# Attention and pooling computed turned, the pool map folded into the branch weights, and the PSUM banks divided anew, in a hybrid attention and expert block

## The chip, the core and the metric

The kernel runs on one core of one Trainium2 chip. The metric is the device time of one execution in microseconds. Everything is float32.

## The reference, cut to what matters

```python
h = rmsnorm(x, norm1_g)                                   # x: 1024 tokens x 1024
q, k, v, u = split(h @ w_in, [512, 640, 768])             # 8 query heads of 64, 2 kv heads, u: 512
# windowed attention: 128 queries against 3 blocks of 128 keys, -slope*|distance|, a sink logit per head
logits = q.k * 64**-0.5 - slopes * dist ;  invalid -> -1e30
probs  = softmax(concat([logits, sink]))[..., :-1]
A = probs @ v                                             # 1024 x 512
# pooling: 4 groups of 128 channels, windows 2, 4, 8, 16
mixed = mean over the window of u - u
P = (mixed[group] @ pool_w[group]) * pool_scale           # 1024 x 512
y = sigmoid(gate_A(h)) * (A @ w_branch[0]) + sigmoid(gate_B(h)) * (P @ w_branch[1])
x = x + y @ w_out
h2 = rmsnorm(x, norm2_g)
# experts: 8 heads; scores of 2 x 128 keys per head, top 16 of each, top 16 of the 256 sums, softmax
act = gelu(u_table[idx] . h2) * gate ;  x = x + sum(act * v_table[idx])      # 16384 experts
out = rmsnorm(x, norm_final_g)
```

## The kernel before, in words

There are three stages. The **projection stage** (lines 225 to 440) takes eight tiles of 128 tokens, multiplies with `w_in`, stores q, k (turned), v and u to scratch in HBM, folds the expert query weights with the keys, and clears the expert gates' table (eight stores of 4 MB). It is one block of the program, closed by a barrier of all engines.

The **mixing loop** runs ten passes, i = 0 to 9. Pass i does attention, pooling and gates for tile i, the branch products, output product and second norm for tile i-1, and the expert scores for tile i-2. Each engine has its own list in a fixed order:

- TensorE: turn h2 (i-2), logits and pooling (i), score 0, four branch products, score 1, gate quarter 2, `weigh` (turn the probabilities, multiply with v), gate 3, score 2, turn `merged`, gate 0, two output products, score 3, gate 1, `finish`.
- VectorE: `attend` (scale and bias the logits, maximum, and the subtraction that gives `mixed`), and in between 96 numbered routing steps (24 for each of 4 chunks: searching the 16 best of the scores, and adding up repeated experts, `add_same`). The evictions of the branch, gate and output banks stand at fixed step numbers: gate 2 at step 52, `weigh` at 66, gate 3 at 72, gate 0 at 80, output at 85 and 89. Steps 18, 42, 66 and 90 make the shifted scores whose exponential ScalarE takes (`weigh_experts`), and ScalarE takes them in order too: the third one before it copies the turned `merged` (`mT`) out of PSUM.
- SyncE: the loads. A stream of 2 MB weight pieces goes through three buffers in the order in which TensorE uses them; `logit_inputs` loads the next tile's q, k and bias, then v and u, and SyncE stands still until the buffers are free.
- GpSimd: 512 scatters of 128 expert gates each for the first four tiles (the dense half), two tiles' heads interleaved, and later 512 gathers of expert rows for the other four (the sparse half).

PSUM has eight banks. Before: `a_dve` (logits, pooling, attention, pool map) 2, `a_act` (turned probabilities and the like) 2, `b_dve` (branch, gate, output) 2, `turns` (h2, scores, merged) 2. A `Ring` hands the banks out in order: `claim` waits until the bank's former content is evicted.

The **expert stage** computes the dense half as products over all 16384 experts, in 32 groups (`expert_u`, gelu, `gate_experts`, `expert_v`, `add_dense`), and the sparse half on VectorE from gathered rows. The tables of gates that the scatter fills are loaded (`load_gate_rows`) once all scatters have landed. The last four chunks of routing, on VectorE, lie at its start, and the first gating (`gate_experts`) is queued behind their ninth step.

## Time and profile before

| | |
|---|---|
| Runs | 2991.66, 2991.93, 3002.26 us, median 2991.93 |
| The profiled execution | 2992.01 us, its span 2990.1 us, mean granted TensorE clock 0.972 |
| TensorE busy | 2815.3 us (94%) |
| VectorE busy | 2259.8 us (76%) |
| ScalarE busy | 516.7 us (17%) |
| GpSimd busy | 1357.5 us (45%) |
| HBM traffic | 1004.73 MB, 336 GB/s over the span |

The span goes from the first to the last instruction; all positions below are microseconds from its start. PE is TensorE, PEld its weight load, DVE VectorE, ACT ScalarE, POOL GpSimd, SPq the queue of SyncE's transfers. One float32 product appears as two records. Times of one engine are busy times; what an engine waited for stands in brackets behind a row.

### The profile page before, as it was taken

What the parts mean: (1) busy time and instruction counts of PE and PEld (TensorE: products, weight loads), DVE (VectorE), ACT (ScalarE), POOL (GpSimd) and SP (SyncE); (2) the same over time, 40 slices, a digit from 0 to 9 for tenths busy, and PEclk for the clock granted to TensorE, in tenths of its full rate; (3) what the DMA queues carried; (4) which work ended last, traced back from release to release, by engine and by line L of the source; (5) the groups of instructions that cost most, each with busy time, mean ns of one, the idle gap of its engine ahead of it and who ended that gap; (6) DMA issues with size and microseconds to landing.
All of it is one profiled execution on the core that took longest, in us unless ns stands there. A gap on an engine that the chain in (4) does not pass through costs nothing.

```text
span 2990.1 us, 24459 instructions
## 1 busy us (share of the span) xinstructions
PE 2815.3 (94%) x7528; PEld 1335.3 (45%) x7528; DVE 2259.8 (76%) x4426; ACT 516.7 (17%) x1424; POOL 1357.5 (45%) x1083
## 2 busy tenths in 40 slices
PE   7989998887898996999999999999999999999996
PEld 4655554443444543444444444444444444444443
DVE  0003258797978868888888888988888888888898
ACT  2222212112021211111111111111111111111112
POOL 1110006677777664044444444544444444445443
PEclk9999999999898998999999999999999999999998
DMA  8999775856557588399999999999999999999997
GB/s 311 348 384 307 244 248 181 258 182 204 182 180 238 186 253 299 139 375 405 400 413 412 415 411 415 419 411 419 412 410 411 418 414 419 395 415 406 410 410 282
DMA packets 343394, 1004.73 MB, mean 336 GB/s; under 512 B 34848, under 2 KB 207520, under 8 KB 258144
## 3 DMA queue, kind: packets, MB, share of 16 engines
q0 software_dynamic: 94496, 555.81, 45.9%
q1 hardware_dynamic: 232256, 413.80, 39.2%
q10 hardware_dynamic: 16512, 33.55, 2.9%
q8 instruction: 61, 1.00, 0.1%
q14 instruction: 69, 0.57, 0.1%
HBM read 938.05 MB, written 65.01 MB: 335 GB/s over the span
## 4 chain that ended last, share of the span: by engine, by line
PE 48%; DVE 22%; DMA 13%; issue 6%; POOL 1%; ACT 1%; DVEq 0%; POOLq 0%; ACTq 0%
PE bank L945 16%; PE bank L958 16%; DMA region<-in_peer_uv,chosen 13%; PE bank L937 5%; PE bank L908 3%; PE bank L927 3%; DVE region L1416 3%; DVE region L1401 3%; PE bank L823 2%; POOL region L806 1%; DVE region L1445 1%; DVE region L1248 1%; DVE region L1362 1%; DVE region L1359 1%; DVE again L1365 1%
## 5 line engine op out<-in xcount | busy, mean ns | idle before, releaser
L806 POOL DMA_INDIRECT region<-in_peer_uv,chosen x512 | 819.9, 1601 | 964.9 <-DVE region L1416 788.0
L945 PE MATMUL bank<-region 128*128 128x512 f32 x2048 | 888.9, 594 | 14.5 <-DMA region<-in_peer_u_t 7.8
L958 PE MATMUL bank<-region 128*128 128x512 f32 x2048 | 884.4, 592 | 0.1
L1401 DVE CUSTOM_DVE_ANT_0 region<-region 128x1024 f32<-128x1024 f32 x512 | 612.6, 1219 | 151.1 <-DMA region<-in_peer_uv,chosen 150.2
L791 POOL DMA_INDIRECT expert_gate_scratch<-region x512 | 507.7, 992 | 452.6 <-DVE region L1367 234.8
L1416 DVE SCALAR_TENSOR_TENSOR region<-region,coef 128x1024 f32<-128x1024 f32 x512 | 655.8, 1281 | 9.2
L945 PEld LDWEIGHTS bank<-region 128*128 128x128 f32 x2048 | 390.1, 191 | 508.3 <-issue 498.0
L958 PEld LDWEIGHTS bank<-region 128*128 128x128 f32 x2048 | 389.0, 190 | 490.3 <-issue 485.8
L1070 ACT ACTIVATE gelu<-dots 128x2 f32<-128x2 f32 x256 | 52.1, 204 | 1290.7 <-DVE dots L1401 1290.6
L937 PE MATMUL bank<-region 128*128 128x512 f32 x512 | 227.3, 598 | 1.1 <-issue 1.1
L927 PE MATMUL bank<-region 128*128 128x512 f32 x512 | 224.5, 592 | 3.4 <-ACT region L1043 3.4
L1445 DVE TENSOR_TENSOR region<-bank,region 128x512 f32<-128x512 f32 x256 | 175.3, 685 | 5.7 <-PE bank L958 5.1
L908 PE MATMUL bank<-region 128*128 128x512 f32 x256 | 122.0, 636 | 47.2 <-issue 32.9
L395 PE MATMUL bank<-region,hT 128*128 128x512 f32 (+1 forms) x384 | 145.8, 541 | 9.4 <-DMA region<-in_w_in 9.4
L927 PEld LDWEIGHTS bank<-region 128*128 128x128 f32 x512 | 96.7, 190 | 122.5 <-issue 118.6
L888 PE MATMUL bank<-region 128*128 128x512 f32 x256 | 121.6, 632 | 31.4 <-DVE region L1206 31.4
L937 PEld LDWEIGHTS bank<-region 128*128 128x128 f32 x512 | 97.2, 192 | 117.8 <-issue 117.8
L1433 DVE TENSOR_TENSOR region<-region 128x512 f32<-128x512 f32 x128 | 88.0, 687 | 78.6 <-ACT region L1078 78.5
L386 DVE COPY u_sb<-bank 128x512 f32<-128x512 f32 x8 | 5.5, 692 | 184.7 <-PE bank L395 184.7
L1073 ACT ACTIVATE coef<-gelu,weight 128x1 f32<-128x1 f32 x512 | 123.1, 287 | 8.4
L395 PEld LDWEIGHTS bank<-region,hT 128*128 128x128 f32 x384 | 75.2, 198 | 73.9 <-issue 63.7
L1078 ACT ACTIVATE region<-bank 128x512 f32<-128x512 f32 x128 | 75.2, 588 | 164.9 <-PE bank L945 164.8
(139 smaller groups left out, 1760.2 us busy)
## 6 DMA issues: line engine op xcount, KB each, us to landing
region<-in_w_gate SPq DMA_DIRECT2D x64, 1024.0 KB
region<-key_weight_scratch SPq DMA_DIRECT2D x64, 1024.0 KB
region<-in_peer_v SPq DMA_DIRECT2D x64, 1024.0 KB, 10.5
region<-in_peer_u_t SPq DMA_DIRECT2D x64, 1024.0 KB, 15.1
expert_gate_scratch<-region ACTq DMA_DIRECT2D x8, 4096.0 KB, 21.9
region<-in_w_out SPq DMA_DIRECT2D x32, 1024.0 KB
region<-expert_gate_scratch SPq DMA_DIRECT2D x128, 256.0 KB, 15.4
region<-in_bias_table SPq DMA_DIRECT2D x8, 1538.0 KB, 8.1
```

Source lines behind the costliest of these rows:

```text
L395: last = nc.tensor.matmul(bank[:, 0:n], hT[:, k, :], win_sb[:, k, at:at + n], start=(k == 0), stop=(k == KC - 1))
L791: pool.indirect_dma_start(gates_of, bass.IndirectOffsetOnAxis(cell[:, r % CELLS, at:at + 1], 0), cell_gate[:, r % CELLS, at:at + 1], None) ...
L806: pool.indirect_dma_start(rows_uv[:, n % RING, :], None, peer_uv[:, :], bass.IndirectOffsetOnAxis(chosen[:, n:n + 1], 0)).then_inc(rows_in ...
L908: last = nc.tensor.matmul(bank[:, :], mT[:, k, :], weights[:, k, :], start=(k == 0), stop=(k == KC - 1))
L927: last = nc.tensor.matmul(bank[:, :], h2T_of(t, k), weights[:, k, :], start=(k == 0), stop=(k == KC - 1))
L937: last = nc.tensor.matmul(bank[:, :], hT_now[:, k, :], weights[:, k, :], start=(k == 0), stop=(k == KC - 1))
L945: last = nc.tensor.matmul(bank[:, 0:DT], u_rows[c % NU][:, k, :], h2T_dense[:, k, :], start=(k == 0), stop=(k == KC - 1))
L958: last = nc.tensor.matmul(bank[:, :], a_rows[c % NA][:, t * P:(t + 1) * P], v_rows[c % NV][:, half * BANK:(half + 1) * BANK], start=(q == ...
L1073: nc.scalar.activation(coef[:, at + j:at + j + 1], gelu[:, at + j:at + j + 1], ACT.Copy, scale=weight[:, n + j:n + j + 1]).then_inc(coef_r ...
L1401: nc.vector.tensor_tensor_reduce(out=row, in0=row, in1=h2_now[s % 2], scale=1.0, scalar=0.0, op0=ALU.mult, op1=ALU.add, accum_out=dots[:, ...
L1416: nc.vector.scalar_tensor_tensor(out=acc, in0=rows_uv[:, n % RING, D:2 * D], scalar=coef[:, at:at + 1], in1=x1_now if n % HK == 0 else acc ...
L1445: nc.vector.tensor_tensor(part, bank[:, :], part, ALU.add).then_inc(v_ring.free, 1)
```

## The change

The probabilities are divided by their sum before they are turned (on ScalarE), and the product with v gives the attention output turned, so that it needs no turning of its own. Two heads of a pair go to partitions 0 to 63 and 64 to 127. The pooling product takes u as the stationary operand and a band matrix that holds the 1/count and the "minus the token", in three kinds (first, middle, last tile), and so gives `mixed` turned. `pool_w` times `pool_scale` is multiplied into the second half of `w_branch` once, at the end of the projection stage. The banks are divided into 2 for logits, 3 for what VectorE evicts, 3 for what ScalarE copies.

```diff
@@ projection stage @@
+                        if t == TILES - 3:
+                            sp.dma_start(pw_sb, pool_w.rearrange("p (g n) -> p g n", g=GROUPS)).then_inc(pool_in, 16)
+                            sp.dma_start(ps_sb, pool_scale).then_inc(pool_in, 16)
+                        if t >= TILES - 2:
+                            b = TILES - 1 - t
+                            sp.dma_start(wb_sb[:, b, :, :], ...)        # before: both behind the loop
+                    def pool_out(g):                                     # ScalarE, behind the last tile
+                        for c in range(2):
+                            bank = fold.filled(act, TILES + g // 2, 2 * (g % 2) + c)
+                            nc.scalar.activation(wb_sb[:, 1, g, c * BANK:(c + 1) * BANK], bank[:, :], ACT.Copy
+                                                 ).then_inc(fold.free, 1)
+                        if t == TILES - 2:                               # VectorE
+                            dve.wait_ge(pool_in, 32)
+                            nc.vector.tensor_tensor(pw_sb, pw_sb, ps_sb.unsqueeze(2).to_broadcast([P, GROUPS, P]),
+                                                    ALU.mult).then_inc(pool_scaled, 1)
+                    def fold_pool(g):                                    # TensorE
+                        for c in range(2):
+                            bank = fold.claim(pe, TILES + g // 2, 2 * (g % 2) + c)
+                            nc.tensor.matmul(bank[:, :], pw_sb[:, g, :], wb_sb[:, 1, g, c * BANK:(c + 1) * BANK],
+                                             start=True, stop=True).then_inc(fold.full, 1)
+                    pe.wait_ge(pool_scaled, 1)
+                    pe.wait_ge(wb_in, 32)
+                    for g in range(GROUPS):
+                        fold_pool(g)
@@ banks @@
-        a_dve = Ring(psum[0:2], sem("a_dve_full"), sem("a_dve_free"), 12)
-        a_act = Ring(psum[2:4], sem("a_act_full"), sem("a_act_free"), 10)
-        b_dve = Ring(psum[4:6], sem("b_dve_full"), sem("b_dve_free"), 2)
-        turns = Ring(psum[6:8], sem("turns_full"), sem("turns_free"), 2)
+        logits = Ring(psum[0:2], sem("logits_full"), sem("logits_free"), QH)
+        b_dve = Ring(psum[2:5], sem("b_dve_full"), sem("b_dve_free"), 3)
+        turns = Ring(psum[5:8], sem("turns_full"), sem("turns_free"), 3)
@@ SyncE @@
                 def logit_inputs(t):
-                    a_act.filled(sp, t - 1, PTR + QH - 1)
-                    a_dve.emptied(sp, t - 1, POOLED)
+                    turns.filled(sp, 0, turn_at["PT", t - 1, QH - 1])
                     load_logit_inputs(sp, t)
-                    a_dve.filled(sp, t - 1, ATTN)
+                    turns.filled(sp, 0, turn_at["pool", t - 1, 0])
+                    if t in (1, TILES - 1):
+                        load_band(1 if t == 1 else 2)
+                    turns.filled(sp, 0, turn_at["attn", t - 1, 0])
                     load_values(sp, t)
@@ TensorE @@
+                def turn_probs(t):
+                    for hd in range(QH):
+                        pe.wait_ge(probs_ready, QH * t + hd + 1)
+                        bank = turns.claim(pe, 0, turn_at["PT", t, hd])
+                        for b in range(3):
+                            last = nc.tensor.transpose(bank[:, b * P:(b + 1) * P], L[:, hd, b * P:(b + 1) * P],
+                                                       ident[:, :])
+                        last.then_inc(turns.full, 1)
+                def pool_means(t):
+                    pe.wait_ge(vu_in, 32 * t + 32)
+                    pe.wait_ge(band_in, 16 * (1 + (t > 0) + (t == TILES - 1)))
+                    bank = turns.claim(pe, 0, turn_at["pool", t, 0])
+                    for g in range(GROUPS):
+                        for b in range(3):
+                            last = nc.tensor.matmul(bank[:, g * P:(g + 1) * P], uw[:, b, g * P:(g + 1) * P],
+                                                    band_sb[:, b, g, :], start=(b == 0), stop=(b == 2))
+                    last.then_inc(turns.full, 1)
+                def weigh(t):
+                    turns.emptied(pe, 0, turn_at["PT", t, QH - 1])
+                    bank = turns.claim(pe, 0, turn_at["attn", t, 0])
+                    for g in range(KVH):
+                        for odd in range(2):
+                            for b in range(3):
+                                last = nc.tensor.matmul(bank[odd * HEAD_DIM:(odd + 1) * HEAD_DIM,
+                                                             g * 2 * P:(g + 1) * 2 * P],
+                                                        vw[:, b, g * HEAD_DIM:(g + 1) * HEAD_DIM],
+                                                        PT[:, 4 * g + odd:4 * g + 4:2, b, :],
+                                                        start=(b == 0), stop=(b == 2))
+                    last.then_inc(turns.full, 1)
                         gate(i, 2)
+                        turn_probs(i)
+                        pool_means(i)
+                        gate(i, 3)
                         weigh(i)
-                        gate(i, 3)
                         gate(i, 1)
-                        finish(i)
@@ ScalarE @@
+                def divide(t):
+                    act.wait_ge(rden_ready, 2 * t + 2)
+                    for hd in range(QH):
+                        nc.scalar.activation(L[:, hd, :], L[:, hd, :], ACT.Copy, scale=rden[:, hd:hd + 1]
+                                             ).then_inc(probs_ready, 1)
-                        weigh(i, r + 1)
+                        divide(i)
+                        probs_turned(i, r + 1)
+                        branch_input(i, "pool", opT)
+                        branch_input(i, "attn", oT)
@@ VectorE @@
-                    bank = a_dve.filled(dve, t, POOLED)          # in attend: the four subtractions go
-                    ...
-                    route(i, 0, 17)
+                    route(i, 0, 16)
                     for c in range(2):
                         for b in range(2):
                             if before:
                                 branch(i - 1, c, b)
-                            route(i, 17 + 6 * (2 * c + b), 23 + 6 * (2 * c + b))
+                            route(i, 16 + 5 * (2 * c + b), 21 + 5 * (2 * c + b))
                     if now:
                         soften(i)
-                    route(i, 41, 52)
+                    route(i, 36, 50)
                     if now:
                         gate(i, 2)
-                    route(i, 52, 66)
-                    if now:
-                        weigh(i)
-                    route(i, 66, 72)
+                    route(i, 50, 66)
                     if now:
                         gate(i, 3)
-                    route(i, 72, 80)
+                    route(i, 66, 80)
                     if now:
                         gate(i, 0)
...
                         gate(i, 1)
-                        finish(i)
-                a_act.emptied(dve, TILES - 1, OT)
+                turns.emptied(dve, 0, turn_at["key", TILES - 1, 3])
```

`probs_turned` and `branch_input` are the former `weigh` and `turned` of ScalarE with the banks of `turns`, and without the wait for the product of two heads before, since the turned probabilities of all eight heads now have a place.

## Rows read from the trace of the kernel before

**Rows 1.** Busy time of each engine by stretch; then clock, DMA share, GB/s

```profile
846.90:976.31 129.41, 112.14 (x337) 57.61 (x336) 108.29 (x325) 23.51 (x48) 90.56 (x92) 0.91 0.65 202
976.31:1082.60 106.29, 102.85 (x330) 51.85 (x330) 79.93 (x285) 22.76 (x48) 72.58 (x75) 1.00 0.69 217
...
1279.50:2939.40 1659.90, 1657.84 (x3857) 733.13 (x3858) 1426.28 (x1862) 248.71 (x883) 800.45 (x498) 1.00 1.01 411
```

**Rows 2.** The page's chain of waits that ended last, by engine

```profile
PE 48%; DVE 22%; DMA 13%; issue 6%; POOL 1%; ACT 1%; DVEq 0%; POOLq 0%; ACTq 0%
```

**Rows 3.** The chain in order of time, 829 to 962: start, us, what

```profile
844.77 0.44 PE bank L864 x4
845.21 0.89 PE bank L875 x8
...
857.50 1.12 DVE region L1172 x4
...
938.98 0.23 ACT shifted L1062
...
940.19 4.16 issue
944.35 16.10 PE bank L908 x32
```

**Rows 4.** VectorE's instructions in order of time, same pass

```profile
906.87 0.16 DVE L1179 TENSOR_TENSOR den<-rsum,sexp 128x8 f32<-128x8 f32 x1
...
938.16 0.68 DVE L1186 TENSOR_TENSOR region<-bank,rden 128x512 f32<-128x512 f32 x1
...
943.56 0.68 DVE L1219 TENSOR_TENSOR region<-bank,region 128x512 f32<-128x512 f32 x1
```

**Rows 5.** TensorE's instructions in order of time, same pass

```profile
853.30 2.92 PE L832 MATMUL bank<-region 128*128 128x128 f32 x24
...
877.22 8.67 PE L888 MATMUL bank<-region 128*128 128x512 f32 x16 [7.27 <-DVE region L1206]
...
931.53 7.03 PE L937 MATMUL bank<-region 128*128 128x512 f32 x16
```

**Rows 6.** TensorE in the pass from 976.31

```profile
1023.00 0.82 PE L852 MATMUL bank<-ident,region 128*128 128x128 f32 x6
...
1031.78 7.03 PE L937 MATMUL bank<-region 128*128 128x512 f32 x16
```

**Rows 7.** ScalarE, one of eight exponentials of a pass

```profile
858.24 0.60 ACT L1003 ACTIVATE region<-region,nshift 128x384 f32<-128x384 f32 x1
```

**Rows 8.** SyncE's queue, same pass: the two output weights

```profile
923.45 7.86 SPq L671 DMA_DIRECT2D region<-in_w_out  x4
```

**Rows 9.** TensorE's first product of the loop; landing of the two `w_branch` loads

```profile
224.04 10.48 PE L823 MATMUL bank<-region 64*128 64x384 f32 x16 [11.96 <-DVEq L92]
...
DMA to landing us min/median/max: 20.1/24.3/28.6
```

**Rows 10.** The scatter: its line (duration, first, last); GpSimd in order of time

```profile
L791 POOL DMA_INDIRECT expert_gate_scratch<-region x512: 952/958/1784, 439.7 to 1173.8; - x171
...
571.38 0.95 POOL L791 DMA_INDIRECT expert_gate_scratch<-region  x1 [9.58 <-DVE region L1367]
...
1154.31 0.96 POOL L791 DMA_INDIRECT expert_gate_scratch<-region  x1 [5.31 <-DMA expert_gate_scratch<-region]
```

**Rows 11.** SyncE's queue: first loads of gate rows; landing of the first

```profile
1190.64 17.11 SPq L689 DMA_DIRECT2D region<-expert_gate_scratch  x6
...
DMA to landing us min/median/max: 15.1/15.1/15.1
```

**Rows 12.** VectorE's first gating; its gelu waits from 1081; TensorE's restart

```profile
1206.71 0.69 DVE L1433 TENSOR_TENSOR region<-region 128x512 f32<-128x512 f32 x1 [3.33 <-ACT region L1078]
...
DVE region L1433 <- ACT region L1078: 9.8, 3, 3.8
...
1279.51 15.66 PE L945 MATMUL bank<-region 128*128 128x512 f32 x32 [4.80 <-ACT region L1078]
```

176 lines of the change are left out of this document (48 added, 128 removed).

## The prediction

> **What bounds the kernel now.** The windows come first, cut at the starts of the loops [rows 1]. From 1279.5 to 2939.4 us TensorE is busy for 1657.8 of 1659.9 us: the expert stage, which the change does not touch and whose length I carry over as it is. What can move is when it starts. Ahead of it runs the mixing loop: one pass (tile) lasts 129.4 us, with TensorE busy for 112.1 and VectorE for 108.3, so neither alone is the limit and the pass must be a chain that changes hands. Four passes are like that, from 458.5 to 976.3; the next lasts 106.3 and has TensorE busy for 102.9, so it, and the three passes ahead of 458.5 (224.0 to 458.5), count as bound by TensorE. The page's chain of waits agrees for the whole: 48% TensorE, 22% VectorE [rows 2].
>
> The chain within one pass shows the hand-overs [rows 3]: VectorE's routing steps to the step that makes the shifted scores, ScalarE's exponential of them at 938.98, `mT` copied, then 4.16 us of "issue", then the output product from 944.35. "Issue" names nobody. VectorE's timeline does: its eviction of gate quarter 3 runs 943.56 to 944.24 [rows 4], and the output product starts 0.1 us later. `b_dve` has two banks, the output claims the bank that gate 3 used, and the program evicts it only at routing step 72, six steps behind the step (66) that frees ScalarE. So the wait is for a PSUM bank, in each of the four passes.
>
> **The change part by part, in one of the four passes.**
> Bank wait. With three banks the first output claims the bank of gate 2, evicted at step 50 now, 52 before. The 4.16 us go [rows 3]. Next late is either `mT` or TensorE itself, below.
> Pooling. The four multiply-subtracts (1.12 us, 1.04 up to the next start) stand on the chain between the maximum and the first routing step [rows 3]; they go. The twelve pooling products (2.92 us [rows 5]) move from behind the logits to behind the turned probabilities; in these passes they lie in TensorE's slack in both places.
> Finish. The turning of the attention output (0.44 us) and the pool map (0.89) stand on the chain between gate 1 and the next logits [rows 3]; they go: 1.33 us.
> Weighing. VectorE's 0.60 us eviction (938.16) is on the chain ahead of step 66; it goes, but gate 3's eviction of the same size now stands there instead [rows 4]. Zero.
> Sum on the chain: 4.16 + 1.04 + 1.33 = 6.5 us.
> Clock. The output product took 16.10 us [rows 3]: TensorE had stood still since gate 0 ended at 938.6 [rows 5]. At the upper clock sixteen products of 512 columns take 2 x 6.87 = 13.7 us (eight start-to-next in the pass at 1031.78 [rows 6]). If TensorE now has no gap there, 2.4 us more go.
>
> New waits. `turn_probs` needs the divided probabilities, so TensorE now waits for VectorE's `soften` (906.87 before [rows 4]; five steps earlier in the program, with one pass of `add_same` behind it instead of ahead, I put it at 896) and for ScalarE's eight divisions. No row shows a 128x384 ScalarE copy from SBUF with a scale; the exponential of that shape takes 0.60 us [rows 7]. The eight cost between nothing (hidden under gate 2) and twice that row, 9.6 us; I take the row itself, 0.5 to 0.6 each, 4 to 5 us. Behind the division on ScalarE wait the eight PSUM copies, and at the fifth of them the exponential for routing step 42, as now. That makes, from the 896: divisions to 901, four copies to 903, the shifted scores at 906, the last turning at 907.5, pooling 2.9, gate 3 6.9 plus 1 to 2 at the lower clock, weighing 5.2, score 2 6.9, `mT` 0.9, gate 0 6.9: 940. Before, gate 0 ended at 938.6. The `mT` copies are ready at about 939 (940.2 less 1.04). TensorE is then late by 1 us at most, and takes the output at the upper clock. So a pass gains between 6.5 and 7.9; I take 7, times 4 = 28.
>
> The weight stream. SyncE now issues the output weights behind the values, and these behind `attn` filled, which is behind gate 3: at about 926, not 923.45 [rows 8]. Values and first weights together are 3 MB; at the 200 GB/s mean of the pass [rows 1] that would be 15 us, at the 410 of the expert stage [rows 1] 7.5. I take 10, landing at 936, before 940. If it takes more than 14 the cover is gone; this is the slow rival.
>
> The three passes ahead and the 106.3 us one. Out go 8 heads of turning and weighing plus the turned pool, 1023.00 to 1031.78 = 8.8 us [rows 6], the pooling 2.9 in its old place, the finish 1.33: 13.0. In come 3.2 (eight turnings paced by ScalarE's copies over three banks), pooling 2.9, and the new weighing. This has 12 products of 256 columns; at 6.87 us for eight of 512 [rows 6] they take 5.2. Sum 11.3: 1.7 us gained. Against it: in the first pass the pooling was hidden behind the first gate's weights (2 us lost), in the second the output weights, now issued later, may be missed by up to 2.9 (there is no score product ahead of them), and in the 106.3 us pass `turn_probs` waits for `soften`. I put the four together at 0, between -6 and +5. The skill's page "TensorE: Matmul & The Clock Gate" (Part 3: Packing small matmuls) says that products on different column tiles of the array run concurrently; the new weighing writes partitions 0-63 and 64-127 in turn. By it the 5.2 us would be up to half as long; no row of before has such a pair, and since three products of one half follow one another, only the seams could overlap. That is the Trainium skill's rule, and it would add up to 10 us to the loop's gain.
>
> The fold in the projection stage. Eight products of 512 columns (6.9 us) and eight copies (0.6 each) are added at the end. TensorE ends there at 212.1 and stands still for 11.96 us until 224.04 [rows 9], while stores drain. The branch weights land 20.1 and 28.6 us after an issue at 167 [rows 9], by 196, one of them now earlier. The fold ends at about 220: nothing, and 7 us if that cover were gone. The pool-scale product on VectorE lies in its idle time. The band loads (0.8 MB twice more) go where the queue has room.
>
> **What caps the gain.** GpSimd scatters 512 columns of expert gates, from 439.7 to 1173.8 [rows 10], 16 at 1.26 us each head, nearly without a pause, and faster routing doesn't shorten that. It waits for VectorE the last time at 571.38 [rows 10]; by then the change has brought some 3 us (1.0 + 0.6 on VectorE's way, the finish 1.3). So the last scatter is issued at 1171, and with the 5.3 us that a head takes to land [rows 10] SyncE may load gate rows at 1177.5. Before, it issued them at 1190.64 [rows 11], because of the last scores, so 10 us of slack lie there. They took 15.1 us to land behind 3 MB of expert weights and the first gathers [rows 11]; those weights will now have landed. I take 4.5, bounds 2 and 15. VectorE's first gating then stands at 1182 instead of 1206.71 [rows 12]; without the cap it would arrive 28 us and 1 us (the finish of the last pass) ahead of 1203.4, where it now begins to wait: at 1174. From there VectorE's tail leads to TensorE's restart at 1279.51 [rows 12], 72.8 us later; 9.8 us of this tail's waits are for the gelu, in three pieces [rows 12], of which the first lies ahead of 1206.71 and the second (3.9) goes, because TensorE is now ahead. So the restart comes at 1182 + 72.8 - 3.9 = 1250.9: 28.6 us earlier.
>
> The Trainium skill's page "DMA: Bandwidth & Descriptors" (Issuing engines are not separate DMA queues) says that transfers of all issuers interleave on the same 16 engines. The 15.1 us agree with it: 3 MB and the gathers were in flight. The gathers follow directly on the last scatter, so by that rule the rows would share with 4 MB and take up to 12 us, which is inside my bounds.
>
> **Total.** The profiled execution took 2992.0 us (span 2990.1, 1.9 around it), the median is 2991.9. 2992.0 - 28.6 = 2963.4.
>
> **The rivals.**
> A, the forecast: loop 22 to 34 us faster, scatter sets the start. 2957 to 2972. Because the scatter caps it, an error in the loop's gain hardly shows: chance 0.55.
> B, rows late: they land 15 us after 1177.5, as before. First gating 1192.5, gain 18: 2974. Chance 0.12.
> C, half the loop's gain, because TensorE becomes the bound of the four passes. Its work there is 112.1 us of 129.4 [rows 1], with waits in it that the new order keeps (7.3 us behind a branch bank [rows 5], shorter with three banks, and the new wait for the division). If the output starts at 944 again, only pooling or finish counts: 2 to 3 us a pass, 10 in all, plus 3.3 of the gelu wait: 2980. Chance 0.15.
> D, absorbed: the expert stage, which from 2105 on follows gathers, gives the time back. Against it: TensorE loses 2 us of 1660 there [rows 1]. 2992. Chance 0.08.
> E, slower: the output weights. If the first wait was a transfer (923.45 to 944.35 is 21 us), the same 21 us from 926, and 2.5 more for the values ahead, put the output at 949.5 instead of 944.35, 5.2 later, less 1.33 at the finish: 4 us a pass, 16 in four, and 3 us each in two others: 2992 + 22 = 3014. It decides once landing takes over 14 us from the issue. Against it: gate 3's eviction ends within 0.1 us of the start. Chance 0.07. The rest, 0.03, is a gain over 37 us.
>
> The main case's own range is 2957 to 2972. The range for 8 in 10 reaches from 2955 (landing in 2 us, 1.26 us head pace kept) to 2984 (C and B inside). What this kernel's measurement can tell from no change is 0.5%, 15 us: faster is below 2977, so A, B, a third of C and the rest: 0.75. Same 0.18 (the rest of C, and D), slower 0.07.
>
> **What would show it.** In the passes 458 to 976: a period of 121 to 123 us; no idle time ahead of the output product beyond 1 us; gate 3's eviction ahead of the shifted scores; output product near 13.9 us. Scatter from about 440 to 1171, with the same two long waits for VectorE. VectorE's first gating waits for a gate row, by 5 to 10 us. Wrong would be: an output product released by its weights; a TensorE gap of over 6 us behind gate 2 that moves gate 0's end past 942; logits of tile 0 starting after 226; an expert stage other than 1660 us.

## The result: 1.6% faster, and faster than the whole range

The changed kernel takes 2945.4 us (median of 4 runs, 2944.58 to 2953.99) against 2992.8 us (4 runs) of the kernel before, a ratio of 0.984 with a 95% interval from 0.981 to 0.987. The prediction was 2963.4 us with a range from 2955 to 2984, so the kernel is 18 us faster than forecast and below the range. Measured again beside the first experiments it took 2953.5 us against 2996.0, ratio 0.987 (0.985 to 0.988).

The profiled execution of after took 2953.99 us (span 2952.2), the longest of its four runs. Against the profiled execution of before this is 38 us, and only their positions can be compared point by point. First the windows of the changed kernel, cut at the same places as in [rows 1] (stretch and length in us, busy time and instructions of PE, PEld, DVE, ACT, POOL, then clock, DMA share, GB/s):

```profile
814.09:934.52 120.43, 105.05 (x298) 51.16 (x297) 105.47 (x318) 27.34 (x56) 88.36 (x90) 0.96 0.72 224
934.52:1041.65 107.13, 102.26 (x297) 50.26 (x296) 78.28 (x280) 27.55 (x56) 79.45 (x81) 0.97 0.69 217
1236.38:2901.50 1665.12, 1660.63 (x3857) 734.36 (x3858) 1425.86 (x1862) 246.83 (x883) 807.25 (x498) 1.00 1.01 410
```

A full pass lasts 120.4 us instead of 129.4; TensorE is busy for 7.1 us less and its granted clock is 0.96 instead of 0.91. The pass behind them is 0.8 us longer than it was (107.1 against 106.3): TensorE, which sets its length, stands still twice in it behind ScalarE, for the first divided head (L1011) and for a copy of turned probabilities (L1019):

```profile
977.69 1.56 PE L855 MATMUL bank<-ident,region 128*128 128x128 f32 x9 [2.34 <-ACT region L1011]
981.70 3.44 PE L855 MATMUL bank<-ident,region 128*128 128x128 f32 x15 [2.45 <-ACT region L1019]
```

The expert stage is 5 us longer in this execution.

The starts of the passes (TensorE's first logits) show where the time came from. Before: 224.0, 278.5, 354.5, 458.5, 587.8, 717.4, 846.9, 976.3, and the restart of the expert stage at 1279.5 [rows 12]. After:

```profile
224.05 2.89 PE L846 MATMUL bank<-region 64*128 64x384 f32 x4 [4.79 <-DVEq L92]
227.24 7.78 PE L846 MATMUL bank<-region 64*128 64x384 f32 x12 [0.30 <-DVE region L1160]
279.92 6.30 PE L846 MATMUL bank<-region 64*128 64x384 f32 x16
352.28 6.30 PE L846 MATMUL bank<-region 64*128 64x384 f32 x16
452.15 6.30 PE L846 MATMUL bank<-region 64*128 64x384 f32 x16
572.85 6.30 PE L846 MATMUL bank<-region 64*128 64x384 f32 x16
...
934.52 6.30 PE L846 MATMUL bank<-region 64*128 64x384 f32 x16
...
1236.38 16.98 PE L945 MATMUL bank<-region 128*128 128x512 f32 x32 [8.82 <-ACT region L1082]
```

| Part of the program | Before, us | After, us | Gain | Predicted |
|---|---|---|---|---|
| up to the first logits | 224.04 | 224.05 | 0.0 | 0 |
| first three passes | 234.5 | 228.1 | 6.4 | 0 for these and the 107 us one, between -6 and +5 |
| four full passes | 517.8 | 482.4 | 35.4 | 28 |
| 976.3 / 934.5 to the restart | 303.2 | 301.9 | 1.3 | |
| restart, in all | 1279.5 | 1236.4 | 43.1 | 28.6, held back by the scatter |
| restart to the end | 1710.6 | 1715.8 | -5.2 | 0 |

Inside a full pass, TensorE in order of time (start, duration, what, count, and in brackets the idle time ahead of it), to be laid beside [rows 3] and [rows 5]:

```profile
843.56 5.12 PE L888 MATMUL bank<-region 128*128 128x512 f32 x8 [5.80 <-DVE region L1185]
...
863.46 1.56 PE L855 MATMUL bank<-ident,region 128*128 128x128 f32 x9 [1.05 <-ACT region L1011]
867.47 2.80 PE L855 MATMUL bank<-ident,region 128*128 128x128 f32 x12 [2.45 <-ACT region L1019]
873.77 0.88 PE L855 MATMUL bank<-ident,region 128*128 128x128 f32 x3 [3.51 <-ACT region L1019]
874.44 4.15 PE L865 MATMUL bank<-region 128*128 128x128 f32 x24
...
885.39 3.29 PE L875 MATMUL bank<-region 128*64 128x256 f32 x24
...
905.98 14.00 PE L908 MATMUL bank<-region 128*128 128x512 f32 x32 [2.49 <-ACT region L1030]
```

The output product now starts behind a wait of 2.5 us that has a name (ScalarE's copies of `mT`), not behind an unnamed one of 4.16 on the chain [rows 3], and takes 14.00 us, not 16.10. The new weighing (L875) takes 3.3 us; the prediction had priced it at 5.2. The new waits inside the turnings (1.05, 2.45, 3.51 us) are about what the prediction laid out there. ScalarE's eight divisions took 0.52 us each, the low end of the 0.5 to 0.6 that had been taken for want of a row:

```profile
862.79 4.16 ACT L1011 ACTIVATE region<-region,rden 128x384 f32<-128x384 f32 x8 [6.61 <-DVE rden L1178]
```

The page's chain of waits that ended last looks different in kind: before, GpSimd was 1% of it [rows 2], now it is

```profile
PE 46%; POOL 16%; DMA 16%; DVE 12%; issue 9%; ACT 1%; SPq 0%; DVEq 0%; POOLq 0%; ACTq 0%
```

with 14% on the scatter's line alone. So the cap that the prediction named is there. Its links, against [rows 10]: the scatter's line (shortest, median and longest duration in ns, first and last start),

```profile
L814 POOL DMA_INDIRECT expert_gate_scratch<-region x512: 952/959/1999, 434.7 to 1159.4; - x171
```

its last wait for VectorE, in GpSimd's order of time,

```profile
563.46 0.96 POOL L814 DMA_INDIRECT expert_gate_scratch<-region  x1 [7.74 <-DVE region L1346]
```

the end of it in the chain of waits (start, us, what),

```profile
1159.44 2.13 DMA expert_gate_scratch<-region
1162.01 8.68 DMA region<-expert_gate_scratch
```

SyncE's loads of gate rows, against [rows 11],

```profile
1161.65 7.03 SPq L714 DMA_DIRECT2D region<-expert_gate_scratch  x6
```

and VectorE's first gating, against [rows 12]:

```profile
1167.63 0.69 DVE L1412 TENSOR_TENSOR region<-region 128x512 f32<-128x512 f32 x1 [5.97 <-DMA region<-expert_gate_scratch]
```

VectorE waits 6 us for a gate row that is loaded directly behind the last scatter: the cap in the form that was forecast, 14 us earlier than forecast.

### The profile page after: what moved, and what is told of

It reads as the page before. It is cut to its first block, busy times and chain, and to the rows that moved or that the text cites. A ratio compares the mean times of both kernels' runs of the same rounds, so it can differ in the third digit from the quotient of the medians.

```text
span 2952.2 us, 23794 instructions
## 1 busy us (share of the span) xinstructions
PE 2791.4 (95%) x7224; PEld 1301.2 (44%) x7224; DVE 2239.1 (76%) x4371; ACT 548.9 (19%) x1496; POOL 1365.8 (46%) x1083
## 4 chain that ended last, share of the span: by engine, by line
PE 46%; POOL 16%; DMA 16%; DVE 12%; issue 9%; ACT 1%; SPq 0%; DVEq 0%; POOLq 0%; ACTq 0%
PE bank L945 17%; PE bank L958 16%; POOL expert_gate_scratch L814 14%; DMA region<-in_peer_uv,chosen 13%; PE bank L409 4%; PE bank L937 3%; DVE region L1395 3%; DVE region L1380 2%; POOL region L829 1%; DVE region L1424 1%; DMA expert_gate_scratch<-region 1%; DMA region<-in_w_in 1%; PE bank L927 1%; PE bank L888 1%; PE bank L908 1%
## 5 line engine op out<-in xcount | busy, mean ns | idle before, releaser
L1424 DVE TENSOR_TENSOR region<-bank,region 128x512 f32<-128x512 f32 x256 | 175.3, 685 | 10.4 <-PE bank L958 9.1
L1198 DVE TENSOR_TENSOR region<-bank,region 128x512 f32<-128x512 f32 x32 | 21.9, 685 | 107.6 <-PE bank L937 97.8
## 6 DMA issues: line engine op xcount, KB each, us to landing
region<-in_peer_u_t SPq DMA_DIRECT2D x64, 1024.0 KB, 14.5
```

Source lines behind the costliest of these rows:

```text
L1424: nc.vector.tensor_tensor(part, bank[:, :], part, ALU.add).then_inc(v_ring.free, 1)
```

## Experiments

Ratios are to the kernel before, measured beside each kernel on the same chip; "restart" is TensorE's product at which the expert stage stops waiting ([rows 12] of before: 1279.5). The same changed kernel measured 0.984 in the first series and 0.987 in the second, so the ratios of different series do not tell apart kernels that lie within 0.3% of each other; there the positions in the traces carry the argument. The halved scatters and the two heads on one half, and the three orders together, were measured in other series than the reference run. Where a ring gets another number of banks, the constant in `open_gates` that counts them was changed with it (not shown).

### The changed kernel again, as the reference

No edit.

> The changed kernel again, beside its variants on the same chip. Expected 2945 us, within 0.3%. In the profile of the first execution the expert stage (restart of TensorE at 1236.4 to the end) took 1715.8 us, against 1710.6 before, and that execution was 8.8 us slower than the three others. Theory R (restart): the gain of 47 us is the 43 us by which the restart comes earlier, and the rest is scatter of the expert stage; then another execution shows a restart at 1236 +- 2 and an expert stage anywhere from 1706 to 1716. Theory E (expert stage): the changed kernel's expert stage is itself 4 to 9 us shorter; then the restart is the same and the stage is at 1707 or below in the usual execution.

Measured: 2953.5 us, ratio 0.987 (0.985 to 0.988); restart at 1235.8, first gating at 1167.3 behind 6.8 us of waiting for its gate row, 1714.0 us from the restart to the end. The positions of the mixing loop repeat within about 3 us. The 44 us at the restart are thus a property of the kernel; the missing piece between them and the whole lies behind the restart, where executions differ on their own: over the profiles of all kernels here, old and new, that stretch lasted 1708 to 1719 us. In this series the whole gain is 42.5 us (2996.0 to 2953.5), no more than the restart gives.

### Two banks instead of three

```diff
-        b_dve = Ring(psum[2:5], sem("b_dve_full"), sem("b_dve_free"), 3)
+        b_dve = Ring(psum[2:4], sem("b_dve_full"), sem("b_dve_free"), 2)
```

> The changed kernel with two banks instead of three for what VectorE evicts. Theory B (the third bank cured the wait for the output product): gate 3's bank is needed by the second product after it, and the pass gets longer than 120.6 us. Theory O (the order cured it: gate 3 is evicted at step 66, ahead of the shifted scores): the first output claims gate 3's bank, evicted before ScalarE's exponential, so the output starts as before at 1.4 to 2.6 us behind gate 0 and the pass stays at 120.6; only the branch products wait longer (about 7 us instead of 5.8), in TensorE's slack. O expects the same time within 3 us, B 12 to 17 us more, less what the scatter hides (6 us).

Measured: 2977.4 us, ratio 0.995 (0.993 to 0.996), 24 us slower than the changed kernel. The full passes take 128.3, 129.0, 129.6 and 127.8 us. The output product of one of them:

```profile
798.78 7.13 PE L908 MATMUL bank<-region 128*128 128x512 f32 x16 [2.59 <-ACT region L1030]
811.38 10.18 PE L908 MATMUL bank<-region 128*128 128x512 f32 x16 [5.46 <-DVE region L1198]
```

Gate 3 is evicted early here, and the first half of the output starts as soon as `mT` is copied (2.59 us) and runs at the upper clock. The wait has only moved: the second half claims the bank of gate 0, which VectorE evicts at routing step 80. The loss of 24 us is more than theory B had put on it (12 to 17 us, less the scatter's share): beside the 5.46 us of waiting, the eight products behind it take 10.18 us instead of 7.13. Everything else of the change, without the bank, brings 0.8 us a pass (128.6 against 129.4, the mean of four each).

### Gate 3 evicted early, in the kernel before

```diff
                     if now:
+                        gate(i, 3)
                         weigh(i)
-                    route(i, 66, 72)
-                    if now:
-                        gate(i, 3)
-                    route(i, 72, 80)
+                    route(i, 66, 80)
```

> The kernel before, with gate 3 evicted ahead of the shifted scores (step 66 instead of 72), two banks. The prediction's account: the 4.16 us wait of the first output product was the whole of it, so each of the four passes loses 3.6 us and the time falls by 14 us. The account after the run with two banks: the second output claims gate 0's bank, evicted at step 80 whatever happens to gate 3, and it started right at that eviction before too (0.7 us of wait); then the first output starts 3.6 us earlier, the second waits 5 us, the pass stays at 129.4 and the time within 3 us of before.

Measured: 2999.7 us, ratio 1.002 (1.001 to 1.003): no gain, but a small loss. The four full passes take 130.8, 131.6, 131.3 and 129.6 us, 1.4 us more on average, which neither account had expected.

```profile
683.28 8.83 PE L908 MATMUL bank<-region 128*128 128x512 f32 x16 [2.64 <-ACT region L1026]
695.97 8.83 PE L908 MATMUL bank<-region 128*128 128x512 f32 x16 [3.85 <-DVE region L1219]
```

The unnamed wait of before is gone, as [rows 4] let expect, and again a wait of the second half for gate 0's bank stands in its place; both halves of the output now take 8.83 us where 7.13 is the length at the upper clock. Moving the eviction alone gains nothing here; what the number of banks does, the next runs show.

### Gate 3 evicted late, in the changed kernel

```diff
-                    route(i, 50, 66)
+                    route(i, 50, 72)
                     if now:
                         gate(i, 3)
-                    route(i, 66, 80)
+                    route(i, 72, 80)
```

> The changed kernel with gate 3 evicted at step 72 again, as before the change, three banks kept. By theory B (three banks suffice) the first output finds gate 2's bank free, the second needs gate 3's, free 5 us after the shifted scores and so before the first output ends (7 us): pass 120.6 less 0.6 (the eviction leaves the chain ahead of step 66), time the same or 1 to 2 us less. By theory O (order is what counts) the pass returns to about 125, 12 to 17 us more in all.

Measured: 2950.3 us, ratio 0.985 (0.984 to 0.987); passes of 119.9, 120.0, 120.2 and 120.1 us, restart 1233.8. With three banks the late order costs nothing; it may bring 0.5 us a pass, since ScalarE's chain through the shifted scores no longer has the eviction ahead of it. The output product waits 0.9 to 2.2 us there, instead of 1.4 to 2.6; that the eviction is the reason is argued, not shown.

### The third bank alone, taken from the ring of turned tiles

The kernel before with `b_dve` on three banks; the ring `turns` (h2, scores, `mT`) is left with one.

```diff
-        b_dve = Ring(psum[4:6], sem("b_dve_full"), sem("b_dve_free"), 2)
-        turns = Ring(psum[6:8], sem("turns_full"), sem("turns_free"), 2)
+        b_dve = Ring(psum[4:7], sem("b_dve_full"), sem("b_dve_free"), 3)
+        turns = Ring(psum[7:8], sem("turns_full"), sem("turns_free"), 1)
```

> The kernel before with nothing of the change but a third PSUM bank for VectorE's ring of gates, branches and outputs; it is taken from the ring that hands turned tiles and key scores to ScalarE, which is left with one bank. Theory B (the bank is nearly all of what the late passes gained: with the change and two banks they took 128 to 129.5 us, with three 120.5): the four passes of 129.4 us fall to about 121 to 123, the first three passes stay as they were (they do not wait for a bank of that ring), TensorE's second wait of the restart comes 25 to 35 us earlier than before's 1279.5, and the kernel takes 2958 to 2968, ratio .988 to .991. Rival M (the middle of the pass counts too, since the products of heads in one run, the missing subtraction and the missing last turning each shorten the same chain): the passes fall only to 124 to 126, the kernel takes 2970 to 2980, ratio .992 to .995. Rival K (the ring left with one bank makes TensorE wait for ScalarE's copies of the turned tiles and eats the gain): 2985 or more. In the first three passes by either theory 0 to 1 us a pass is lost to the single bank.

Measured: 3024.4 us, ratio 1.011 (1.008 to 1.013), slower than before: the rival with the single bank came true.

```profile
793.37 1.54 PE L841 MATMUL bank<-region 128*128 128x64 f32 x6 [8.26 <-ACT region L1014]
...
816.50 0.63 PE L899 MATMUL bank<-ident,region 128*128 128x128 f32 x4 [0.78 <-ACT region L1050]
825.58 1.09 PE L899 MATMUL bank<-ident,region 128*128 128x128 f32 x4 [8.45 <-ACT region L1026]
...
835.34 13.90 PE L908 MATMUL bank<-region 128*128 128x512 f32 x32
```

The output product has no wait and the upper clock, just as hoped, yet the four passes last 132.8 to 137.4 us. The second turning of `mT` must wait 8.45 us for ScalarE to copy the first, and ScalarE stands at the exponential of the shifted scores until VectorE has made them. Behind that turning stands gate 0, which VectorE in turn wants. This run doesn't price the bank; it shows what the ring beside it is for.

### The third bank alone, taken from the ring of turned probabilities

```diff
-        a_act = Ring(psum[2:4], sem("a_act_full"), sem("a_act_free"), 10)
-        b_dve = Ring(psum[4:6], sem("b_dve_full"), sem("b_dve_free"), 2)
+        a_act = Ring(psum[2:3], sem("a_act_full"), sem("a_act_free"), 10)
+        b_dve = Ring(psum[3:6], sem("b_dve_full"), sem("b_dve_free"), 3)
```

> The kernel before with a third PSUM bank for VectorE's ring of gates, branches and outputs once more, this time taken from the ring in which the probabilities of each head are turned (ScalarE copies them from it), so that mT and h2 keep their two banks. The price is that each head's turning waits for the copy of the head before: 0.1 to 0.4 us a head, 1 to 3 us in each of the first three passes, where TensorE sets the time, and up to 3 us in the late passes where it isn't hidden by the waits there. Theory B (the bank is nearly all of what the late passes gained): the four passes of 129.4 us fall to 121 to 124, TensorE restarts at 1252 to 1265, the kernel takes 2965 to 2978. Rival M (bank and shorter middle are needed together, neither alone shortens a pass): the passes stay at 128 to 131 and the kernel takes 2993 to 3005. In the run with the bank from the ring of turned tiles, TensorE ran 8 us ahead of ScalarE at mT and lost it again there; with two banks for mT that stop is gone, and the first wait behind the gates is again that for ScalarE's copy of mT ahead of the output product.

Measured: 2968.8 us, ratio 0.991 (0.989 to 0.992); 27 us faster than before by a bank alone. A full pass from start to start, with its output product:

```profile
709.99 6.30 PE L823 MATMUL bank<-region 64*128 64x384 f32 x16
...
803.56 14.00 PE L908 MATMUL bank<-region 128*128 128x512 f32 x32 [1.20 <-ACT region L1026]
...
833.43 6.30 PE L823 MATMUL bank<-region 64*128 64x384 f32 x16
```

The passes take 122.9, 123.3, 123.4 and 123.4 us; restart 1254.8. The first three passes lose 4.5 us in all (234.5 to 239.0), the price of the single turning bank, which the changed kernel doesn't pay. So the bank is worth 6.2 us of a full pass when it is added to the old code (517.8 to 492.9 us for the four) and 8.1 us when it is taken from the new (482.4 to 514.6).

### No subtraction on VectorE

```diff
                     bank = a_dve.filled(dve, t, POOLED)
+                    if t:
+                        dve.sem_inc(a_dve.free, 1)
+                        return
                     for g in range(GROUPS):
```

> The kernel before, in which VectorE leaves out the pooling subtraction (L1179) in every pass but the first, so that the pooled channels of seven passes keep their first values. The prediction took 1.04 us of every pass of 129.41 us as the price of that subtraction, because the chain of waits runs through VectorE between pass start and branch products. Theory P (the term is right): the four passes of 129.41 us fall to 128.4 and the whole kernel by 4 to 5 us, about 2989 to 2990 against 2994. Rival O (the pass is set where the second output product waits for the bank of gate 0, and VectorE reaches that eviction by its own list of work): the same 1.04 us is saved, since VectorE's list is 1.04 us shorter ahead of it, so the time alone can't part P from O; what parts them is the idle before the first output product: by P it goes from 4.16 us to about 4.16 with everything ahead 1.04 earlier, by O it shrinks by 1 us or the second output's wait shrinks. Rival N (VectorE has slack ahead of the branch): the passes stay at 129.4 and the time within 1 us.

Measured: 2989.5 us against 2994.5, ratio 0.999 (0.998 to 1.000), so the whole time alone doesn't show a gain. The four full passes do: 514.5 us, 128.6 each, against 517.8, 129.4 each, before: 0.8 us a pass for a subtraction of 1.04. Both halves of the output product of the last of them, and their waits:

```profile
937.71 8.55 PE L908 MATMUL bank<-region 128*128 128x512 f32 x16 [7.07 <-issue]
946.68 7.13 PE L908 MATMUL bank<-region 128*128 128x512 f32 x16 [0.42 <-DVE region L1222]
```

The waiting did not shrink: it is 7.07 us against 5.8 before, and the second half waits a little (0.42 us) for gate 0's bank. The term is right in kind and slightly too large; whether the missing 0.2 us is lost at that bank is not shown.

### Both heads of a pair on the same half

The changed kernel with the second head of each pair written to partitions 0 to 63 as well, where it overwrites the first.

```diff
-                                last = nc.tensor.matmul(bank[odd * HEAD_DIM:(odd + 1) * HEAD_DIM,
+                                last = nc.tensor.matmul(bank[0:HEAD_DIM,
```

> The changed kernel with both heads of a pair weighed into partitions 0 to 63, so that the products cannot lie on different column halves (the attention result is wrong by that). Theory H (products on the two column halves run side by side): the 12 products of 256 columns take 5.2 us instead of 3.2, the first three passes and the 107 us one get 2 us longer each, the last wait of the scatter for VectorE comes 6 us later and with it the restart: time 4 to 7 us more. Rival (a product on 64 columns is cheaper in itself): 3.2 us stay, time unchanged.

Measured: 2955.7 us, ratio 0.988 (0.986 to 0.990).

```profile
529.54 5.39 PE L875 MATMUL bank<-region 128*64 128x256 f32 x24
578.12 6.30 PE L846 MATMUL bank<-region 64*128 64x384 f32 x16
...
698.61 6.30 PE L846 MATMUL bank<-region 64*128 64x384 f32 x16
```

The twelve products take 5.39 us on one half of the array's columns and 3.3 us on two. By this case's rows products that write different partition halves do run beside each other. This is the Trainium skill's rule ("TensorE: Matmul & The Clock Gate", Part 3: Packing small matmuls) that matmuls on different tile positions of the array run concurrently; the measurement agrees with it. The first three passes take 234.0 us instead of 228.1, so 5.9 of the 6.3 us arrive there. The full passes stay at about 120.4 to 121.2: there the weighing lies in TensorE's slack. The scatter's last wait for VectorE comes at 568.70, 5.2 us later than at 563.46, but the last scatter only 2.2 us and the restart 3.1 us later (1239.5). So the expected 4 to 7 us of the whole time are not shown: the interval overlaps that of the reference run.

### Half of the scatters, in the changed kernel and in the one before

Both leave out half of the expert gates' scatters (256 of 512), so that the gates they would write stay zero; the waits that count landed scatters were halved with them.

```diff
-                    for j in range(TOPK):
+                    for j in range(TOPK // 2):
```

> The changed kernel with 8 of each head's 16 scatters left out (256 instead of 512). Theory S (the scatter sets the start of the expert stage): the first gating no longer waits the 6 to 7 us, the gate rows are loaded behind the last expert weights at about 1149 and land by 1160 to 1164; restart 3 to 7 us earlier, time 3 to 7 us less; VectorE's routing is the next limit right behind, so no more than that. Rival (scatter only seems to hold it): no change within 1 us.

> The kernel before with the same half of the scatters left out. Theory S: before, the scatters had landed 10 us ahead of the load of gate rows, which waited for the last scores, so nothing changes (within 3 us). If the scatter slowed the passes by its traffic or held VectorE, the time falls.

Measured: the changed kernel 2944.2 us, ratio 0.984 (0.982 to 0.985); the one before 2990.1, ratio 0.998 (0.997 to 0.999). The scatter ends at 939 and 964. In the changed kernel the first gating needs no gate row any more:

```profile
1159.99 0.67 DVE L1412 TENSOR_TENSOR region<-region 128x512 f32<-128x512 f32 x1
```

That is 7.3 us earlier than in its reference run; the restart is at 1228.8, 7.0 earlier. So the scatter holds the changed kernel back by 7 us. In the kernel before the first gating moves by only 0.4 us (1206.3) and doesn't wait for a gate row in either run; its restart is nevertheless 4.3 us earlier (1275.2), and the median 3.9 us lower, a little more than the 3 us that were allowed. Where these come from was not looked into.

### The scatter's last heads in another order

The changed kernel, with the last twelve heads taken in turn from tiles 2 and 3, so that a head seldom follows one of the same tile, for whose landing it must wait.

```diff
-                heads = sorted((t * 4 + hd, t, hd) for t in range(DENSE) for hd in range(PEER_HEADS))
+                late = [(2, 3), (3, 1), (2, 4), (3, 2), (2, 5), (3, 3), (2, 6), (3, 4), (2, 7), (3, 5), (3, 6), (3, 7)]
...
+                heads = [(0, t, hd) for t, hd in first + [(3, 0)] + late]
```

> The changed kernel with the scatter's heads in another order: the last heads of tile 3 alternate with heads of tile 2, so that two heads, not four, wait for the landing of the head before. Theory S (the scatter sets the start of the expert stage, first gating at 1167.6 with VectorE waiting 6.0 us for it): the last scatter comes some 10 us earlier and the restart up to 6 us, time 3 to 6 us less. Rival (VectorE's routing alone sets it): no change beyond 1 us.

Measured: 2947.2 us, ratio 0.984 (0.983 to 0.986), 6 us faster than the reference run. The scatter ends at 1140.4 and waits less for its own transfers:

```profile
L817 POOL DMA_INDIRECT expert_gate_scratch<-region x512: 953/959/1996, 433.3 to 1140.4; - x171
...
  DMA expert_gate_scratch<-region: 31.5, 7
```

against 51.7 us in ten waits. The first gating is at 1163.1 and the restart at 1231.3, 4.5 earlier. The scatter's length isn't its instructions alone; where the program makes a head wait for the head before it, 5 us of landing lie on its path. From the last wait for VectorE to the last scatter it is 578.5 us here and 598.6 in the reference run; the 20 us between them are the 20 us by which these waits shrank.

### Three orders together

Gate 3 late, the scatter's order, and the column halves taken in turn inside the sum over blocks.

```diff
-                        for odd in range(2):
-                            for b in range(3):
+                        for b in range(3):
+                            for odd in range(2):
```

> The changed kernel with three orders changed and no work: gate 3 evicted after step 72 instead of 66 (as in e7), the scatter's late heads alternating between tiles (as in e8), and in the weighing products the two column halves taken in turn inside the sum over blocks instead of three products of one half after the other. Theory S (the savings add where they act on different places): e8 gave 6 us by the scatter and the restart of TensorE, e7 3 us by shorter passes, and since the restart at 1231.3 was then set by gates at 1163.05 with only 3.4 us of waiting, the passes' gain is kept only as far as the scatter keeps up: 2942 to 2946, ratio to before .982 to .984. Rival T (the scatter or the landing behind it caps everything): 2946 to 2949, with the first gating waiting longer than 3.4 us for the gate rows. On the weighing alone: it takes 3.2 to 3.3 us now; if three products after another kept the halves only partly side by side it falls towards 2.7 us (half of 5.4), if the halves already run fully beside each other it stays at 3.2.

Measured: 2942.5 us, ratio 0.984 (0.982 to 0.986).

```profile
807.88 6.30 PE L849 MATMUL bank<-region 64*128 64x384 f32 x16
...
880.15 2.81 PE L878 MATMUL bank<-region 128*64 128x256 f32 x24
...
899.50 14.00 PE L911 MATMUL bank<-region 128*128 128x512 f32 x32 [1.73 <-ACT region L1033]
...
928.03 6.30 PE L849 MATMUL bank<-region 64*128 64x384 f32 x16
```

The weighing takes 2.8 us, nearly the half of 5.39: taken in turn, the halves overlap almost wholly; three of one half after another keep four fifths of that gain. The passes are 120.1 us, the first gating is at 1156.1 behind only 2.1 us of waiting, and TensorE restarts at 1224.9, 11 us earlier than in the reference run. The ratio shows nothing beyond what the scatter's order gave alone (0.984 both); the intervals overlap, and the stretch behind the restart lasted 1715.8 us here and 1709.7 there. It has the lowest median of all kernels run, but the chance that it beats the scatter's order alone is not established.

## Why the prediction was wrong

**What held.** The bound was read rightly: a chain that changes hands, in which TensorE waits for a PSUM bank. Adding that bank alone gave 27 us. What the reading missed is that with two banks the second half of the output waits for gate 0's bank right behind the first wait, so that curing the first alone gains nothing; as the change brought the bank, the forecast did not suffer from it. No output product was released by its weights; the fold at the end of the projection cost nothing, its cover shrinking from 11.96 us [rows 9] to 4.79; the new wait for the divisions cost the four full passes nothing (in the 107 us pass it and the copies behind it stand for 4.8 us of TensorE's time, as the prediction had allowed); VectorE's first gating waited 6 us for a gate row, the forecast being 5 to 10; and from there to the restart it took 68.8 us where 72.8 - 3.9 = 68.9 had been forecast.

**The full pass: 8.9 us, not 7.** The terms were 4.16 (bank), 1.04 (pooling), 1.33 (finish) and 2.4 (clock), 8.9 in all, and 8.85 is what each of the four passes gained. The step that failed is the one that took 7 out of "between 6.5 and 7.9", on the ground that TensorE would itself be late by up to 1 us and the clock only half recovered. The output product took 14.00 us in full, even behind a gap of 2.5 us. TensorE was not late: gate 0 ended 89.4 us into the pass, not 93.1 (940 less 846.9), as the weighing took 1.9 us less than its price and gate 3 (7.03 us) had no part at the lower clock. The prediction's own steps from 907.5 add up to between 938.2 and 939.2, not 940, so that the lateness wasn't in them either. By the parts: bank with its clock 6.2 in one direction and 8.1 in the other (4.16 + 2.4 = 6.6 predicted), the subtraction 0.8 (1.04). The pieces of the 6.2 and the 8.1, 4.16 of waiting and 2.4 of clock, were not measured apart; nor was the finish. What the sum hides is that the parts are not independent: without the bank the rest brings 0.8, with it 2.6. This step is worth 7 us over four passes.

**The first three passes: 6.4 us, not 0.** The weighing was priced at 5.2 us from products of full width, and the two halves were allowed to overlap at "the seams" only. This is the failed step of the largest consequence for the method: the rule that spoke against the number stood beside it and was argued away without a row. With both heads on one half the products take 5.39, so the price was right for that; on two halves they take 3.3. Taking that away costs 5.9 of the 6.4 us. Pass by pass the change lost 1.5 us in the first, where TensorE waits 5.3 us ahead of the first gate, much as forecast, and gained 3.7 and 4.2 in the next two. With the 0.8 us lost in the 107 us pass, the four together gained 5.6 us, just outside the -6 to +5 that were allowed. By the Trainium skill's page "TensorE: Matmul & The Clock Gate" (Part 3: Packing small matmuls) the estimate would have been as little as half, 2.6 us; with the halves taken in turn the run shows 2.8.

**The cap: 14.4 us too late.** This is the step that failed for the time as a whole: the term put it outside the range, because the prediction let it swallow whatever else the loop gained. Forecast for the first gating 1182, measured 1167.6. Its parts, forecast against measured:

| Step | Forecast | Measured | Difference |
|---|---|---|---|
| last wait for VectorE, earlier by | 3 | 7.9 | 4.9 |
| from there to the last scatter, us | 602.4, as before | 596.0 | 6.4 |
| last scatter to SyncE's load of gate rows, us | 6.5 | 2.2 | 4.3 |
| that load to the first gating, us | 4.5 | 6.0 | -1.5 |

The first line follows in the main from the first three passes: they end 6.4 us sooner, and with the weighing on one half this wait is back at 568.70. The third took the 5.3 us of [rows 10], the wait of a head behind one of its own tile, for the landing of the last scatter too; that one landed in 2.1 us, the quickest of all (their median is 5.1), and in the reference run it took 2.1 us too. Why it is quicker than the others isn't shown. The second was treated as rigid, "faster routing doesn't shorten that", and it isn't: in the ten profiles with the unchanged order and all 512 scatters it ran from 588 to 602 us, while the scatter's waits for its own landings summed to 35 to 53 us. The kernel before, the only one at hand, showed the longest. Why it differs from run to run isn't settled.

**Behind the restart.** 14.5 of the 18 us are the restart. In the profiled execution the expert stage took 5 us back, so that it lies 9.4 us below the forecast. The median execution lies 8.6 us below the profiled one, and no profile of it exists; whether the stretch behind the restart was shorter there is likely but only argued.

**The chances.** The chance of 0.03 for "a gain over 37 us" and the lower end of 2955 rested on the cap. The reason given for 2955, landing in 2 us instead of 4.5, takes only 2.5 us off 2963.4 and gives 2961, so that end had no working under it. The cap's own bounds were drawn only for how rows land (2 to 15 us), not for when the scatter ends.

## What to carry to other kernels

When an engine waits for a PSUM bank, count the banks between it and the evicting engine before moving the eviction: with too few, the next product in the ring inherits the wait, as the early eviction of gate 3 showed with two banks in both kernels, and savings elsewhere in the loop arrive only in part (the rest of this change brought 0.8 us a pass with two banks, 2.6 with three); and a bank taken from a neighbouring ring can cost more than it brings. A cap on a forecast deserves error bars of its own, on every link of it, since it turns the errors of all other terms into one-sided ones. Products that fill half of the array's columns should be priced beside each other when they write different partition halves, and issued in turn.

## What the runs showed of the hardware

- Twelve float32 products of 128x64 against 256 columns took 5.39 us on one half of the output partitions, 3.3 us when three of one half followed three of the other, and 2.8 us in turn. The duration of a single record stayed at 0.38 us in all three; only the distance between starts changed.
- The output product took 14.00 us behind a gap of 2.49 us, all of it at the upper level of 2.4 GHz (granted clock 1.00 over it). It took 16.10 us before, where TensorE had stood still from 938.6 to 944.35 [rows 3, 5]: the granted clock was 0.50, which is 1.2 GHz, from 944.35 to 948.0, and 0.87 over the whole product. The granted clock of the whole pass rose from 0.91 to 0.96.
- Scatters of 128 single elements start every 1.26 us and, where a wait for their landing is on the path, mostly add 5 to 6 us each time (ten waits, 50.0 us in all).
- ScalarE scaled 128x384 float32 from SBUF to SBUF in 0.52 us.
